# A gathered expert layer's coefficients in DRAM: laid out by load instead of by store

### Which function is being tuned?

```python
def peer_ffn(h, w_q, sub_keys, u_tab, v_tab):
        ...
        g = jax.nn.softmax(fv, axis=-1).reshape(C, PEER_HEADS * PEER_TOPK)
        u = u_tab[eidx]
        a = jax.nn.gelu(jnp.einsum('ted,td->te', u, hb).astype(jnp.float32), approximate=False)
        coef = (g * a).astype(hb.dtype)
        vv = v_tab[eidx]
        return jnp.einsum('te,ted->td', coef, vv)
```

### What was edited?

The DRAM tensor `coefs` holds the same 24 MB in another order: [load, i, group of 32 tokens, (8 j, 32 t)] instead of [group of 32 tokens, i, (128 j, 32 t)]. A store of half a group, one run of 8 KB per partition before, becomes eight runs of 1 KB per partition, 128 x 12 KB apart. A load, twelve runs of 1 KB per partition before, becomes one run of 12 KB per partition, and the whole load is contiguous in DRAM. Bytes, number of DMAs, their order, buffers and waits are as before.

```diff
-    Gd = nc.dram_tensor("coefs", [12, 128, 128 * 32], F32, kind="Internal").ap()
+    Gd = nc.dram_tensor("coefs", [16, 128, 12, 256], F32, kind="Internal").ap()
...
-                    sp.dma_start(Gd[tt * 4 - 4 + part][:, 2048 * half:2048 * half + 2048],
-                                 stage[part % 2][:, 64 * half:64 * half + 64, :].rearrange("p j t -> p (j t)")).then_inc(
+                    sp.dma_start(Gd[8 * half:8 * half + 8, :, tt * 4 - 4 + part, :].rearrange("g i x -> i g x"),
+                                 stage[part % 2][:, 64 * half:64 * half + 64, :].rearrange(
+                                     "p (g j) t -> p g (j t)", j=8)).then_inc(
                                      *up(f"coefs out {part % 2}", tt, part, by=16))
...
-                sp.dma_start(Gb[j // 8 % 2].rearrange("p (h x) -> p h x", h=12),
-                             Gd.rearrange("h i x -> i h x")[:, :, 32 * j:32 * j + 256]).then_inc(
+                sp.dma_start(Gb[j // 8 % 2], Gd[j // 8].rearrange("i h x -> i (h x)")).then_inc(
                                  *up(f"coefs in {j // 8 % 2}", j // 8, by=16))
```

### What does the profiler show before the change?

One profiled execution on the slowest core, in us unless ns is written; L12 is line 12 of the kernel. 1 busy time (PEld: TensorE's weight loads), 2 busy tenths in 40 slices (PEclk: granted clock), 3 DMA queues, 4 the chain that ended last, 5 costly groups with the idle time before them and its releaser, 6 DMA issues.

```text
span 3209.4 us, 42667 instructions
## 1 busy us (share of the span) xinstructions
PE 3087.8 (96%) x16801; PEld 2692.1 (84%) x16801; DVE 2010.7 (63%) x3594; ACT 1273.0 (40%) x2173; POOL 795.4 (25%) x515
## 2 busy tenths in 40 slices
PE   8999999989999999999998999999999997999999
PEld 6769989878888888888887778999999996887877
DVE  5576565653332464333357755898989767887877
ACT  6464443433332334232334632435444543333332
POOL 1000110100000020000003100686766764444442
PEclk9999999999999999999999999999999998999999
DMA  4303221233333323333232022688878889999997
GB/s 125 108 28 99 60 67 54 74 111 99 94 96 99 118 92 92 93 98 99 81 92 69 1 87 65 203 280 313 298 272 317 294 313 370 347 342 338 335 339 262
DMA packets 234375, 539.36 MB, mean 168 GB/s; under 512 B 24816, under 2 KB 91632, under 8 KB 231104
## 3 DMA queue, kind: packets, MB, share of 16 engines
q1 hardware_dynamic: 196736, 400.27, 38.2%
q0 software_dynamic: 37440, 136.36, 11.6%
HBM read 484.10 MB, written 52.46 MB: 167 GB/s over the span
## 4 chain that ended last, share of the span: by engine, by line
PE 70%; DVE 13%; DMA 10%; ACT 2%; POOL 2%; issue 2%; SPq 1%; DVEq 0%; ACTq 0%
PE bank L382 22%; PE bank L385 15%; PE bank L2385 13%; DMA gl<-acts 7%; DVE vsl L2863 3%; PE bank L2544 3%; PE bank L1109 2%; DVE y_row L2430 2%; PE bank L1119 2%; PE bank L2816 2%; DMA eu<-in_peer_u 2%; PE bank L1058 2%; PE bank L1070 2%; POOL etl L2373 2%; PE bank L505 1%
## 5 line engine op out<-in xcount | busy, mean ns | idle before, releaser
L332 DVE TENSOR_TENSOR wl<-raw,wh 128x1024 fp32r<-128x1024 f32 (+2 forms) x241 | 296.9, 1235 | 643.6 <-ACT wh L317 643.4
L317 ACT CAST wh<-raw 128x1024 fp32r<-128x1024 f32 (+2 forms) x241 | 250.1, 1040 | 657.0 <-PE bank L382 367.2
L2373 POOL TENSOR_TENSOR etl<-eu,eth 128x1024 fp32r<-128x1024 f32 x128 | 317.1, 2478 | 393.0 <-ACT eth L2369 392.1
L2385 PE MATMUL bank<-peerhh,eth 128*128 128x384 f32 x1024 | 349.3, 341 | 14.7 <-POOL etl L2373 14.0
L2385 PE MATMUL bank<-peerhl,eth 128*128 128x384 f32 x1024 | 344.1, 336 | 0.0
L2385 PE MATMUL bank<-peerhh,etl 128*128 128x384 f32 x1024 | 344.0, 336 | 0.0
L2816 PE MATMUL bank<-vsh,coefh 128*128 128x512 f32 x768 | 301.1, 392 | 23.5 <-DVE coefl L2883 23.5
L2410 POOL DMA_INDIRECT taken<-in_peer_v,gb x128 | 232.8, 1818 | 299.2 <-DVE y_row L2430 292.6
L2816 PE MATMUL bank<-vsl,coefh 128*128 128x512 f32 x768 | 300.6, 391 | 0.0
L2816 PE MATMUL bank<-vsh,coefl 128*128 128x512 f32 x768 | 300.3, 391 | 0.0
L2369 ACT CAST eth<-eu 128x1024 fp32r<-128x1024 f32 x128 | 135.7, 1061 | 190.5 <-DMA eu<-in_peer_u 190.1
(11 more groups left out here) (571 smaller groups left out, 7255.9 us busy)
## 6 DMA issues: line engine op xcount, KB each, us to landing
eu<-in_peer_u SPq DMA_DIRECT2D x128, 512.0 KB, 4.5
vb<-in_peer_v SPq DMA_DIRECT2D x128, 512.0 KB, 5.2
raw<-in_ada_w SPq DMA_DIRECT2D x48, 512.0 KB, 3.9
acts<-eg SPq DMA_DIRECT2D x128, 192.0 KB, 3.8
coefs<-stage SPq DMA_DIRECT2D x24, 1024.0 KB, 7.1
gd<-coefs SPq DMA_DIRECT2D x16, 1536.0 KB, 13.0
gl<-acts SPq DMA_DIRECT2D x128, 192.0 KB, 6.5
raw<-in_ffn_w_gate SPq DMA_DIRECT2D x44, 512.0 KB, 3.7
```

The source lines that it names most:

```text
L317: act.copy(parts_of(c)[0], raw_of(c)).then_inc(*up("w rounded", c))
L332: dve.tensor_tensor(lo, raw_of(c), hi.bitcast(F32), ALU.subtract).then_inc(*up("w split", c))
L2373: pool.tensor_tensor(Et[j % 3][1], Eu[j % 2], Et[j % 3][0].bitcast(F32), ALU.subtract).then_inc(*up("u split", j))
L2385: t = pe.matmul(b, tb[un][:, k * 128:(k + 1) * 128], peer_h[hn][:, k, 1:4, :], start=k == 0 and i == 0, stop=k == 7 and i == 2)
```

### What were the times without the change?

| | |
|---|---|
| median of 3 runs | 3216.65 us (3211.93 to 3217.33) |
| profiled execution | 3211.23 us, span 3209.4 us |
| TensorE (PE) busy | 3087.8 us, 96% |
| VectorE (DVE) busy | 2010.7 us, 63% |
| ScalarE (ACT) busy | 1273.0 us, 40% |
| GpSimd (POOL) busy | 795.4 us, 25% |
| DMA, mean over the span | 168 GB/s |
| coefficients out, 24 stores of 1024 KB | 7.1 us from issue to landing |
| coefficients in, 16 loads of 1536 KB | 13.0 us from issue to landing |

### What was expected?

TensorE was taken to bound the summing stage, busy 521.18 of 528.00 us. Savings of 5 us in its waits and 1 us at the start, less 1 us for stores, gave 5 us saved: 3211.6 us, range 3202 to 3221.

### Faster or slower?

Change in run time: -0.34%.

The kernel with the change takes 3204.66 us (median of 12 executions), the one before 3214.58 us in 12 executions beside it: ratio 0.9966, 95% interval 0.9956 to 0.9977. It is faster by 10 to 11 us (the medians differ by 9.9, the ratio stands for 10.9), clear of noise. The profiled execution has a span of 3203.8 us, against 3209.4. Of the 12 executions of the kernel with only the stores changed, further down, one took 4451.27 us at a granted clock of 0.648 against 0.985 to 0.989 in the others; its median and ratio are those of the other eleven.

A forecast was written before the change was run, and what follows sets the result against it.

The forecast's parts named there:

- The 106 us of VectorE's waits are not on the path: Summing stage: VectorE waits 106.0 us for `gl`, but four buffers of split coefficients absorb nearly all of it.
- The load lands in about 10 us: Coefficient loads in the summing stage: with runs of 12 KB, landing in perhaps 10 us instead of 13.0.
- 5 of 6.8 us are saved in the summing stage: TensorE's waits on the coefficient chain add up to 6.8 us, in five places; 5 us of them go.
- 1 us comes back at the start of the stage: Start of summing: TensorE waits 16.7 us, VectorE first on gathered rows sharing DMA engines with the first load; 1 us saved.
- The stores in 1 KB runs cost 1 us: Activations' stage: stores of 1,024 runs of 1 KB crowd the `eu` loads, costing 1 us.
- The other side, packets of 12 KB that hold up the gathers: First sums' gathers land later behind 12 KB packets, small-run stores delay `eu`: 4 us each, 3225 us; slower had chance 0.11.
- the sum of 5 us: Whole kernel: 5 + 1 - 1 = 5 us saved, near the bound of what can be told from no change.

### Why the forecast had the right mechanism and half the size

**Main cause.** The change saved 10 to 11 us of 3214.58 (ratio 0.9966, 0.9956 to 0.9977) because a load of 1,536 KB of coefficients, once in eight blocks, lands in 9.8 us in runs of 12 KB per partition instead of 13.0 us in runs of 1 KB. It stands in one queue ahead of the next activations. VectorE, which prepares each block for TensorE, lost 106.0 / 15 = 7.1 us on average for each such load, could regain only 8 x (4.08 - 3.27) = 6.5 us in eight blocks (a block takes TensorE 4.08 us and VectorE 3.27), and so used up its lead; now it loses 47.2 / 15 = 3.1 us and TensorE runs from its first summing matmul to its last without a wait, 525.0 us instead of 534.3.

**The 106 us of VectorE's waits are not on the path: right.** They fell by 58.8 us and the stage by 9.3. With most of VectorE's row sums left out and the loads untouched, VectorE waited 139.2 us and the sums took 525.5 us.

**The load lands in about 10 us: right** (9.8 us), but the forecast had no working for it, so the closeness is in part luck. With only the loads changed to 12 KB per partition (read in one piece from the old layout, so in the wrong order of elements), the kernel took 3204.23 us, against 3204.66 with everything: the long run in the load is the whole of the gain. That the load is also contiguous in DRAM does not matter: laid out so, but in runs of 1 KB, it landed in 12.8 us and the kernel took 3212.23 us (ratio 0.9991, 0.9981 to 1.0002). The Trainium skill, "DMA: Bandwidth & Descriptors", section "Why small descriptors are slow (HBM only)", states a fixed overhead of some 3 cycles for each packet beside one cycle per 32 bytes. An estimate from that rule: 1 KB costs 35 cycles instead of 32, 9% at most. The traces agree in sign only: the load is 25% shorter, (13.0 - 9.8) / 13.0, beside other traffic, and the measurement decides.

**5 of 6.8 us are saved in the summing stage: wrong, this is the term that was mis-sized.** It was 9.3 us, for two reasons. TensorE's waits were taken from the row of its matmuls, 6.8 us without the start of the stage; the row of its weight loads, 9.4 us in seven places, was the fuller one, and so was the length of the stage against its matmuls: 2304 starts 0.227 us apart are 523 us, and it took 534.3 (without a wait, after the change, 525.0). And a quarter of the wait was thought to stay. But lead is a balance: once a load costs VectorE less than it regains before the next one, and less than the lead that the buffers hold, nothing is left. Loads that cost 7.1 us (the kernel before) and 7.2 us (only the stores changed) left five and seven waits of TensorE's matmuls inside the stage; with loads that cost 3.1 us (the change), 3.5 (only the loads changed), 3.9 (runs of 4 KB) and 0.8 us (each load spread over six blocks in pieces of 256 KB) none was left.

**1 us comes back at the start of the stage, as the first load is quicker but gathered rows come last there: borne out, as far as one profile of each kernel can tell.** TensorE's wait there went from 16.7 to 14.3 us. In all four kernels whose first load is in runs of 1 KB it was 16.0 to 16.7 us, in all three with longer runs 14.3 to 15.6 us, some 1.3 us less on average, and VectorE's wait for the first gathered row was 10.2 to 10.4 us in the four, 9.7 to 10.0 in the three.

**The stores in 1 KB runs cost 1 us: the size of it stays open.** They land in 8.7 us instead of 7.1, and the activations' stage beside them took 652.7 to 655.6 us in the three profiles with short store runs, 650.1 to 652.9 us in the four without; the two ranges overlap, and their means are 2.4 us apart. The times don't show it: changing the loads alone and changing both differ by 0.4 us, and the stores alone gave a ratio of 0.9991 (0.9981 to 1.0002).

**The other side, packets of 12 KB that hold up the gathers: did not happen.** The gathers of the summing stage land in 7.4 us, against 8.1 before. The Trainium skill, "DMA: Bandwidth & Descriptors", section "Queues, rings and completion order", has each DMA engine take turns between its queues packet by packet; the trace shows no harm to the gathers from longer runs.

**So no change, at 0.51, was put ahead of faster, at 0.38,** since the sum of 5 us, 0.16% of the time, was held to be near the bound of what can be told from no change. With the stage's loss read as 9.3 us, the same sum is 9 us, 0.29% of the time, near the 0.31% by which the medians differ.

What stays open: why 4 KB runs land in 11.4 us and not nearer to 9.8, and how much of a load's time comes from the other queue's gathers, which shared the DMA engines in every run.

### What carries over to other kernels?

Where a helper engine feeds the bound one through a few buffers, compare what a periodic late transfer costs the helper with what it regains until the next one: under that margin, and under the lead that the buffers hold, the waits are free; over it they reach the bound engine, and a small cut can remove all of them. Take the loss from the length of the stage against the pace of its matmuls, not from one row of waits. If the transfer is long because of its size, cutting it into pieces between the others does as much as longer runs: with six pieces of 256 KB in runs of 1 KB the kernel took 3203.28 us.

### What did the runs show of the hardware?

The same 1,536 KB land in 12.8 to 13.0 us as 1,536 runs of 1 KB, 11.4 us as 384 runs of 4 KB and 9.8 us as 128 runs of 12 KB, in a stage where the DMA engines are at 0.93 to 0.96 whichever it is. A store of 1,024 KB took 7.1 us in runs of 8 KB (7.1 to 7.8 us in the kernels that kept them) and 8.5 to 8.8 us in runs of 1 KB: what the layout costs on the stores is small beside what it gains on the load. And a DMA share of 0.95 was no sign that fewer bytes or longer runs were needed: spread evenly, the same traffic left TensorE without a wait inside the stage, and VectorE with 12.5 us in all.
